# Hybrid GLA and sparse-attention block on eight cores: row transposes between the GLA sums, other slots for late loads, the bias strip on the load queue, products and squares in another order

## The diff under test

- `WARMUP` is 36 instead of 30. `few_sums` and `spread_few` come one feature tile later.
- At the end of FFN 1, DVE makes the last `xl` tile before it adds the last two squares. POOL waits for all squares (`ss_acc`) before it forms `wl` for `gk` 1, and copies `hown` after that. PE's `norm_sum` comes one feature tile into `gk` 0.
- SP issues the four `strip` transfers behind the last streamed weight tile; ACT issues none.
- `ke` of the last head and `qe` are multiplied on DVE between the second and third row of logits instead of on POOL.
- PE transposes the four softmax row tiles behind the third and the sixth of the 8 GLA sums, not around the GLA value product; ACT's third gate comes behind its first copy of a GLA sum, and its copies of the transposes go with them. The GLA value product waits for each sum's copy by itself.
- `late_gla` is first taken by `dv0` and `late_bias` by `dv1`, so that `ub0` takes the ring slot that `dv0` had.

```diff
--- before.py
+++ after.py
@@ -57,7 +57,7 @@
 GLR = slice(GLR_ROWS[0], IW_ROW)
 LINE = 592
 BANK = 512
-WARMUP = 30
+WARMUP = 36
 CONSTS = 5
 GATE_BANKS = (4, 5, 7)
 SPAN, SPANS = 88, NT // 88
@@ -108,7 +108,7 @@
 PIECES = 4
 EARLY_EVERY, EARLY_FROM = 2, 8
 
-LATE = {"gla": LOAD["dv1"], "bias": LOAD["ub0"], "rows": LOAD["ub1"], "tokens": LOAD["f1g0"],
+LATE = {"gla": LOAD["dv0"], "bias": LOAD["dv1"], "rows": LOAD["ub1"], "tokens": LOAD["f1g0"],
         "values": LOAD["f0g0"]}
 
 SLOT, BEFORE = [], []
@@ -403,6 +403,11 @@
                 if rest == 0 and 0 <= piece < EARLY * PIECES:
                     n, i = divmod(piece, PIECES)
                     own(LOADS[n], slice(i * RCOLS // PIECES, (i + 1) * RCOLS // PIECES))
+            sp.wait_ge(s["line_st"], 16)
+            sp.wait_ge(s["act_lo"], FT)
+            for t in range(TILES):
+                sp.dma_start(strip[:, t, :], bass.AP(bias_line, t * (AH // TILES) * LINE + OWN - 1,
+                                                     [[LINE, AH // TILES], [-1, OWN], [1, NT]])).then_inc(s["strip_in"], 16)
             for name in LOADS[EARLY:]:
                 own(name)
             for c in range(2):
@@ -423,8 +428,10 @@
             pool.wait_ge(s["w_lo"], SPLIT)
             pool.wait_ge(s["ss_acc"], KT - 1)
             for g in range(SPLIT, G_END):
+                if g == G_MISC + 2:
+                    pool.wait_ge(s["ss_acc"], 2 * KT - 1)
                 lo(g)
-                if g == G_MISC + 1:
+                if g == G_MISC + 2:
                     pool.wait_ge(s["evac"], G_MISC)
                     pool.tensor_copy(hown[:, :, :], hT[:, :, OWN0:NT]).then_inc(s["hown_ok"], 1)
 
@@ -446,12 +453,10 @@
                 pool.tensor_tensor(d[:, :, 1, :], b[:, :, 1, :], mid, ALU.subtract).then_inc(s["lvl_d"], 1)
                 pool.tensor_tensor(d[:, :, 0, :], mid, b[:, :, 0, :], ALU.subtract).then_inc(s["lvl_d"], 1)
 
-            for h in range(GH):
+            for h in range(GH - 1):
                 pool.wait_ge(s["ek_ok"], h + 1)
                 pool.tensor_tensor(ke[:, h, :], ke[:, h, :], kT[h][:, 0:OWN0], ALU.mult).then_inc(s["ke_ok"], 1)
             pool.wait_ge(s["qo_ok"], 1)
-            pool.wait_ge(s["qe_e"], 1)
-            pool.tensor_tensor(qe[:, :], qe[:, :], qo[:, :], ALU.mult).then_inc(s["qe_ok"], 1)
             pool.wait_ge(s["ko_ok"], GH)
             pool.wait_ge(s["lvl_e"], 1)
             for l, m in enumerate(LEVELS):
@@ -537,11 +542,6 @@
                     gained(m, V_MIX)
                     square(m)
 
-            act.wait_ge(s["act_lo"], FT)
-            act.wait_ge(s["line_st"], 16)
-            for t in range(TILES):
-                act.dma_start(strip[:, t, :], bass.AP(bias_line, t * (AH // TILES) * LINE + OWN - 1,
-                                                      [[LINE, AH // TILES], [-1, OWN], [1, NT]])).then_inc(s["strip_in"], 16)
             act.activation(rms2[:, :], eps[:, :], ACT.Sqrt)
             act.wait_ge(s["ss_sum"], 2)
             root(two(sq[0][:, :]), wide(4), s["rms_ok"])
@@ -654,12 +654,13 @@
                 act.wait_ge(s["lm_ok"], t + 1)
                 act.activation(pr[:, t, :], pr[:, t, :], ACT.Exp, scale=-1.0, bias=nmax[:, t:t + 1],
                                accum_out=rowsum[:, t:t + 1]).then_inc(s["p_ok"], 1)
-            gate(2, "gb1", gb)
             for m in range(KT):
                 act.wait_ge(s["zt_mm"], m + 1)
                 act.activation(zTg[:, m, :], pb[:, m % 2, 0:GH * OWN], ACT.Copy).then_inc(s["zt_ok"], 1)
-            for t in range(TILES):
-                weights_T(2 + t, t, 4 + 2 * (t % 2), 5 + 2 * (t % 2), 0)
+                if m == 0:
+                    gate(2, "gb1", gb)
+                for t in {2: (0, 1), 5: (2, 3)}.get(m, ()):
+                    weights_T(2 + t, t, 4 + 2 * (t % 2), 5 + 2 * (t % 2), 0)
 
             for j in range(2):
                 act.wait_ge(*ring_free(f"gv{j}"))
@@ -826,11 +827,11 @@
                         chunk_mm(0, KT, xh, xl, (s["x_lo"], 0), ks)
                         chunk_mm(1, KT, xh, xl, None, ks)
                 elif g == 2:
-                    chunk_mm(2, KT, xh, xl, None, range(0, 2))
+                    chunk_mm(2, KT, xh, xl, None, range(0, 3))
                     few_sums()
-                    chunk_mm(2, KT, xh, xl, None, range(2, 5))
+                    chunk_mm(2, KT, xh, xl, None, range(3, 6))
                     spread_few()
-                    chunk_mm(2, KT, xh, xl, None, range(5, KT))
+                    chunk_mm(2, KT, xh, xl, None, range(6, KT))
                 elif g > 1:
                     chunk_mm(g, KT, xh, xl)
                 if g == 5:
@@ -857,8 +858,9 @@
                 mm.then_inc(s["z_mm"], 1)
 
             chunk_mm(G_MISC, KT, xh, xl, (s["x_lo"], KT))
+            chunk_mm(G_MISC + 1, KT, xh, xl, None, range(0, 1))
             norm_sum()
-            chunk_mm(G_MISC + 1, KT, xh, xl)
+            chunk_mm(G_MISC + 1, KT, xh, xl, None, range(1, KT))
             chunk_mm(G_MISC + 2, KT, xh, xl)
             pe.wait_ge(s["evac"], G_MISC + 1)
             pe.wait_ge(s["line_ok"], 2)
@@ -1040,16 +1042,27 @@
             pe.wait_ge(s["pt_ok"], 4)
             pe.wait_ge(s["pl_ok"], 2)
             pe.wait_ge(s["lg_ok"], TILES)
+
+            def row_T(t):
+                pe.wait_ge(s["pn_ok"], t + 1)
+                pe.wait_ge(s["pt_ok"], 2 * t + 2)
+                pe.wait_ge(s["pl_ok"], max(2, t + 1))
+                if t == 1:
+                    pe.wait_ge(s["gate_ev"], 3)
+                weights_T(t, 4 + 2 * (t % 2), 5 + 2 * (t % 2), 0)
+
             for m in range(KT):
                 if m >= 2:
                     pe.wait_ge(s["zt_ok"], m - 1)
                 weighted(m, m % 2, lambda x: x[:, AH * OWN:ROWS], lambda x: x)
+                for t in {2: (0, 1), 5: (2, 3)}.get(m, ()):
+                    row_T(t)
 
             def gla_values(j):
-                if j == 0:
-                    pe.wait_ge(s["zt_ok"], KT)
                 pe.wait_ge(*loaded(f"gv{j}"))
                 for k in range(KT):
+                    if j == 0:
+                        pe.wait_ge(s["zt_ok"], k + 1)
                     for g in range(2):
                         h = 2 * g + j
                         c = (2 * k + g) * DV
@@ -1058,15 +1071,7 @@
                                        start=k == 0, stop=k == KT - 1)
                 mm.then_inc(s["ring_used"], 1)
 
-            for t in range(TILES):
-                pe.wait_ge(s["pn_ok"], t + 1)
-                pe.wait_ge(s["pt_ok"], 2 * t + 2)
-                pe.wait_ge(s["pl_ok"], max(2, t + 1))
-                if t == 1:
-                    pe.wait_ge(s["gate_ev"], 3)
-                weights_T(t, 4 + 2 * (t % 2), 5 + 2 * (t % 2), 0)
-                if t == 1:
-                    gla_values(0)
+            gla_values(0)
             gla_values(1)
 
             pe.wait_ge(s["pt_ok"], 2 * (TILES + 2))
@@ -1296,8 +1301,10 @@
                                              op0=ALU.mult, op1=ALU.add).then_inc(s["evac"], 1)
                     if last and m:
                         x_low(m - 1, V_MIX, 1)
-                        add_square(m - 1)
+                        if m < KT - 1:
+                            add_square(m - 1)
             x_low(KT - 1, V_MIX, 1)
+            add_square(KT - 2)
             add_square(KT - 1)
 
             uown = u[:, :, OWN0:NT]
@@ -1406,8 +1413,14 @@
                 dve.tensor_tensor_reduce(pr[:, t, :], pr[:, t, :], score[:, :], -1.0, 3.0e38, ALU.add, ALU.min,
                                          nmax[:, t:t + 1]).then_inc(s["lm_ok"], 1)
 
-            for t in range(TILES - 1):
-                logits(t)
+            logits(0)
+            logits(1)
+            dve.wait_ge(s["ek_ok"], GH)
+            dve.tensor_tensor(ke[:, GH - 1, :], ke[:, GH - 1, :], kT[GH - 1][:, 0:OWN0], ALU.mult).then_inc(s["ke_ok"], 1)
+            dve.wait_ge(s["qo_ok"], 1)
+            dve.wait_ge(s["qe_e"], 1)
+            dve.tensor_tensor(qe[:, :], qe[:, :], qo[:, :], ALU.mult).then_inc(s["qe_ok"], 1)
+            logits(2)
 
             dve.memset(pr[:, TILES:TILES + 2, OWN0:NT], 0.0).then_inc(s["az_ok"], 1)
             dve.wait_ge(s["az_ok"], 1)
```

## The computation

```python
h = h + 0.5 * swiglu(rmsnorm(h, norm_ffn1), w_gate, w_up, w_down)      # D_FF = 2816
u = rmsnorm(h, norm_mix)
(gq, gk, gv, gr, glr, dq, dk_, dv_, iq, ik, iw, ga, gb) = split_in(u @ w_in)
y_a = gla_mixer(gq, gk, gv, gr, glr, ...)      # 4 heads, gated linear attention
y_b = dsa_mixer(dq, dk_, dv_, iq, ik, iw, rel_bias)   # indexer scores, top 128, softmax, 8 heads
merged = sigmoid(ga) * (y_a @ w_up_a) + sigmoid(gb) * (y_b @ w_up_b)
h = h + merged @ w_out
h = h + 0.5 * swiglu(rmsnorm(h, norm_ffn2), ...)
return rmsnorm(h, norm_final)[:, N_META:]
```

## Where the time went without the edit

| | us |
|---|---|
| median of 3 runs | 701.01 |
| lowest, highest | 700.36, 701.23 |
| the profiled execution, own time | 701.92 |
| its span on the slowest core (core 1) | 700.1 |
| spans of cores 0 to 7 | 697.0, 700.1, 694.0, 697.5, 699.1, 693.2, 696.7, 695.9 |
| PE busy on core 1 | 680.3 |
| DVE, ACT, POOL busy | 271.7, 209.8, 190.3 |

### Profiler output for the unedited kernel

One profiled execution on the slowest core, in us unless ns is written; L12 is line 12 of the kernel. 1 busy time (PEld: TensorE's weight loads), 2 busy tenths in 40 slices (PEclk: granted clock), 3 DMA queues, 4 the chain that ended last, 5 costly groups with the idle time before them and its releaser, 6 DMA issues. The chain is left out here.

```text
span 700.1 us, 11490 instructions; the slowest of 8 cores (693.2 to 700.1 us)
## 1 busy us (share of the span) xinstructions
PE 680.3 (97%) x5079; PEld 582.3 (83%) x5079; DVE 271.7 (39%) x346; ACT 209.8 (30%) x328; POOL 190.3 (27%) x134
## 2 busy tenths in 40 slices
PE   8999999999999999999999989999999999999986
PEld 8999999999999999999999988745666777863343
DVE  3553443354245423542354876195533000020101
ACT  4632322322232223222322623217644231111110
POOL 0244523642454245424543441010090000000000
PEclk9999999999999999999999999999999999999998
...
DMA packets 24505, 123.44 MB, mean 176 GB/s; under 512 B 2864, under 2 KB 5680, under 8 KB 19976
## 3 DMA queue, kind: packets, MB, share of 16 engines
...
...
## 5 line engine op out<-in xcount | busy, mean ns | idle before, releaser
L419 POOL TENSOR_TENSOR wl<-raw,wh 128x1024 fp32r<-128x1024 f32 (+2 forms) x94 | 170.3, 1815 | 264.9 <-ACT wh L472 239.4
L758 PE MATMUL pb<-xh,wh 128*128 128x264 f32 x784 | 161.4, 287 | 5.6 <-DVE xl L1226 3.9
L758 PE MATMUL pb<-xh,wl 128*128 128x264 f32 x784 | 160.2, 286 | 0.0
L758 PE MATMUL pb<-xl,wh 128*128 128x264 f32 x784 | 160.1, 285 | 0.0
L472 ACT ACTIVATE wh<-raw 128x1024 fp32r<-128x1024 f32 (+2 forms) x97 | 80.6, 831 | 260.1 <-PE pb L758 237.0
L758 PEld LDWEIGHTS pb<-xh,wh 128*128 128x128 f32 x784 | 122.5, 189 | 8.1 <-issue 3.9
L758 PEld LDWEIGHTS pb<-xl,wh 128*128 128x128 f32 x784 | 121.8, 189 | 0.0
L758 PEld LDWEIGHTS pb<-xh,wl 128*128 128x128 f32 x784 | 121.8, 189 | 0.0
L758 PE MATMUL pb<-ah,wh 128*128 128x264 f32 x352 | 71.8, 285 | 0.3 <-POOL wl L419 0.3
L758 PE MATMUL pb<-ah,wl 128*128 128x264 f32 x352 | 71.6, 285 | 0.0
L758 PE MATMUL pb<-al,wh 128*128 128x264 f32 x352 | 71.6, 285 | 0.0
...
## 6 DMA issues: line engine op xcount, KB each, us to landing
ring<-in_w_own SPq DMA_DIRECT2D x19, 2048.0 KB, 17.0
...
late_gla<-in_w_own SPq DMA_DIRECT2D x3, 2048.0 KB, 17.0
late_bias<-in_w_own SPq DMA_DIRECT2D x3, 2048.0 KB, 22.2
...
late_rows<-in_w_own SPq DMA_DIRECT2D x2, 2048.0 KB, 14.4
```

Source lines behind the costliest of these rows:

```text
L419: pool.tensor_tensor(wl[:, g % SPLIT, 0:cols], raw[:, g % RAW, 0:cols], f(wh[:, g % SPLIT, 0:cols]), ALU.subtract).then_inc(s["w_lo"], 1)
L758: mm = pe.matmul(pb[:, b + i, 0:HALF], w, x[:, k, i * HALF:(i + 1) * HALF], start=k == 0 and n == 0, stop=k == kts - 1 and n == 2)
```

## On the chip

The kernel now needs 1.1% less time.

The changed kernel takes 692.90 us (median of 4 runs, 692.36 to 694.11) against 700.68 us of the kernel before (4 runs). The ratio is 0.9894, with a 95% interval of 0.9881 to 0.9907.

The account below looks back on a forecast made before the run. PE, busy 680.3 of 700.1 us, bounds the kernel; only waits and low clock can be won. 2.09 + 1.7 + 0.85 + 0.74 + 0.94 + 0.51 = 6.8, plus 0.7 = 7.5 us; forecast 693.5 us, range 690.8 to 697.2.

Parts of the forecast that it names:

- the GLA sums: Third GLA sum: ACT's copy ahead of its gate removes PE's 0.51 us wait; extra changes of product kind cost at most 0.1.
- the slots: Late load slots: earlier `dv0` and `ub1` leave the queue empty when `late_tokens` is released; 0.7 us, bounds 0 to 2.3.
- The norm behind FFN 1: End of FFN 1: making the last `xl` before the additions wins PE's 2.09 us wait and 1.7 us of low clock.
- the strips: Before `gate_z`: strips off ACT's queue let the root follow `norm_sum` at once; both `gate_z` waits go, 0.85 us.
- I cost it at nothing: SP's load queue: issuing the strips there costs 0, since its next load would come only at about 430 us.
- the slower rival: Strips on SP's queue hold the loads, `gr1` lands late and PE waits 18 us: 711.5 us; chance 0.04.
- The GLA rows: Ahead of the `X` products: POOL, with one `ke` and `qe` fewer, ends earlier; PE's 0.94 us wait goes, at worst 0.
- the moved products cost POOL what they saved: GLA rows rival: DVE's `ke` and `qe` hold POOL, which ends 2.7 us later than forecast: 694.9 us; chance 0.08.
- The start: Warm-ups: six more products, 1.5 us, fit core 1's 1.8 us idle, gaining nothing; `few_sums` one tile later loses its 0.7 wait.
- the issue-to-data delay falls into `f0u1`: Low bound at the slots: the `late_tokens` delay is already covered by the load `f0u1`, so the gain there is 0.
- The tail: From the release of `late_tokens` (606.22 us) the load queue never rests; time won earlier moves that release and the end.

Follow-up runs that it names:

- The four experiments: Strips back on ScalarE, or old norm order, in the changed kernel: 699.0, 695.74 us; strips on SP, or new order, alone in the kernel before: 698.28, 701.69 us.
- the sixth experiment: The changed kernel with `ke` of the last head and `qe` multiplied on POOL again: 694.55 us, ratio 0.9912.
- The pieces: The changed kernel with `utok` laid out by output tile and the `f1g0` load issued in four pieces during the last eight sums: 694.06 us, ratio 0.9895.

## Review

### Why the prediction was right, and where it was not

The forecast was 693.5 us with 690.8 to 697.2; it is 692.9. The total of 7.5 us stands beside 7.8, and that it comes so near is partly luck: the GLA sums gave 0.56 us more than forecast and the slots 0.7 less. For the other cores 5 to 7 us were forecast, and the mean of all eight gained 7.8. By its own steps:

**The norm behind FFN 1: the wait right, its price not.** The wait of 2.09 us and the fall of the clock are gone, as forecast. The `xl` pass of 2.86 us shrank by DVE's order alone: without POOL's hold it shrank as well, and what the hold keeps short are the two additions. The step that failed is the attribution. I wrote down 2.09 + 1.7 us for the order at the norm, as if they were won by it, and 0.85 for the strips. The four experiments show that 3.8 us won at the norm reach nothing while ACT issues the strips: in the kernel before, `gate_z` starts 14.4 to 15.2 us behind `norm_sum` on every core, whatever stood between. Cores 2, 3 and 6, which show no fall of the clock at 410 to 427 us, wait 1.6 to 2.0 us at `gate_z` instead, and cores 1, 4 and 5, which show it, wait 0.2 to 0.85. Cores 0 and 7 wait 1.6 us there and show their fall behind that wait, at 427.0 and 426.2 us. That was in the trace of before: the two terms pay for each other, and only the strips' move frees both.

**The strips.** The chain came out 1 to 2 us better than forecast: the root at 413.19 us, the reciprocal at 413.92 (forecast 415.5) and `mz` done at 420.74 (forecast 422.5), with PE there at 424.5, so 3.7 us of slack for 3. Undoing the move alone costs the whole gain, and undoing the order alone about half of it. "I cost it at nothing" on the load queue holds: `gr1` is issued at 428.62 us and lands 8.97 us later, 8.7 before, and the slower rival (711.5 us) did not come. The Trainium skill (DMA: Bandwidth & Descriptors, "Queues, rings and completion order") has each DMA engine take a queue's descriptors in order; here that load was issued at 428.62 us, and the engines' share was still 0.13 until 430 us, so it had at most some 1.4 us of the strips ahead of it, and the 8.97 against 8.7 us bear out 0.3 us of cost at the most.

**The GLA rows.** 0.94 us forecast, 1.0 measured by the sixth experiment. But the cover was thinner than I said. POOL ended at 516.74 us, 0.3 us before PE's first product with `X` at 517.0, where I had 1.3 us, or 0.1 at the bound. What DVE's two passes cost POOL lay near the far end of my bounds, 0.9 of 1.1 us: they took 1.59 + 1.39 = 2.98 us, and added 1.59 - 1.37 = 0.22 to each of three `ke` and 0.63 - 0.45 = 0.18 to the first product with `X`. The rival "the moved products cost POOL what they saved" had the right mechanism and the size wrong: 0.9 us given back of 2.1, and not 2.7 us. The Trainium skill (SBUF, State Buffer, "SBUF: two separate sides") gives VectorE and GpSimd an exclusive lock that an instruction holds to its end; the rows agree with that here, at 2.86 beside 2.81 us for `xl`, and at 3.71 us for two additions beside 2.86 in the experiment without the hold.

**The GLA sums: under-sized.** 0.51 us forecast, 1.07 measured on every core. I had cost the changes between kinds of products at 0.1 us or less, against the change. They were 0.55 us for it.

**The start.** The warm-ups cost and gave nothing in the median, as forecast. The wait at `few_sums` is gone.

**The slots: over-sized.** 0.7 us forecast, and the kernel with the old table shows none in any stretch of PE up to the release, and none in the landing. The empty queue was there as forecast, and it was not a gain: around the release the engines did less (a share of 0.39 instead of 0.78), and `late_tokens` landed 9.6 us after its issue on the mean of the cores, 10.0 before. The low end of my bounds, "the issue-to-data delay falls into `f0u1`", was the case: `f0u1` had nearly ended at the release of `late_tokens`.

**The tail.** The end did move with the release of `late_tokens`: 7.4 us earlier by the means of the cores (604.0 to 596.6), and 7.8 at the end. The pieces narrow down what that says. The tail is tied to the release of that slot only together with those of the two behind it, which PE gives with products that come 4 and 12 us later. All of them move when PE is earlier, so the forecast was not hurt; of an edit that moves one of them alone by 5 us, about 1 was left at the end of the loads.

Why the means of the tail lie between 90.9 and 93.0 us in kernels whose tails are the same code was not settled. It is as large as the parts that the single experiments were to find. The traces show in which two pieces it lies. From the release of `late_tokens` to the landing of the last load the means range from 82.8 to 84.7 us. From that landing to the end it takes 7.2 to 8.9 us on 75 of the 96 cores and 9.5 to 10.0 on the other 21; the granted clock is at its lower level when the last load lands on 20 of these 21, and on none of the 75. Why the landing itself moves stays open.
